# A decoder layer on eight cores: sums of squares of q and k in two f32r parts, one product for the attention sum, x's sum three slices later

## What was changed

The squares of k and q are split as the down weights are: ScalarE copies them to f32r (high part), VectorE subtracts (low part), and TensorE multiplies a matrix of ones in f32r by both parts. Two q tiles go into one product of 260 columns; k gets a 258th column of zeros. The second pair of q tiles is summed inside the next convolution tile. GpSimd adds the two pair sums of the attention squares itself, so that one f32 product is left of two. The sum for x moves from slice 1 to slice 4 of tile V. The x1g tile takes the place of xg.

```diff
@@ buffers @@
-        k_sq = sbuf("k_sq", [P, KW])
+        k_sq = sbuf("k_sq", [P, KW + 1])
+        k_sq_hi = sbuf("k_sq_hi", [P, KW + 1], F32R)
+        k_sq_lo = sbuf("k_sq_lo", [P, KW + 1], F32R)
+        q_sq_hi = sbuf("q_sq_hi", [P, GROUP, FW], F32R)
+        q_sq_lo = sbuf("q_sq_lo", [P, GROUP, FW], F32R)
+        head_ones_r = sbuf("head_ones_r", [P, P], F32R)
-        x1g = sbuf("x1g", [P, KT, FW])
+        x1g = xg[:, :, 0:FW]
@@ gpsimd @@
+            pool.wait_ge(set_up, 3)
+            pool.memset(k_sq[:, KW:KW + 1], 0.0).then_inc(set_up, 1)
...
+            def join_attn_pairs():
+                pool.wait_ge(attn_added, 2)
+                pool.tensor_tensor(a_pair[:, 0, :], a_pair[:, 0, :], a_pair[:, 1, :], ALU.add).then_inc(attn_added, 1)
...
                     for g in range(2):
                         add_attn_squares(g)
+                    join_attn_pairs()
@@ scalar @@
-            act.wait_ge(set_up, 3)
+            act.wait_ge(set_up, 4)
+            act.activation(head_ones_r[:, :], head_ones[:, :], ACT.Copy).then_inc(head_ones_rounded, 1)
...
-            act.activation(k_sq[:, :], k_raw[:, :], ACT.Square).then_inc(k_squared, 1)
+            act.activation(k_sq[:, 0:KW], k_raw[:, :], ACT.Square).then_inc(k_squared, 1)
+            act.wait_ge(k_squared, 1)
+            act.activation(k_sq_hi[:, :], k_sq[:, :], ACT.Copy).then_inc(qk_sq_hi, 1)
...
                 act.activation(q_sq[:, j, :], q_raw[:, j, :], ACT.Square).then_inc(q_squared, 1)
+                if j % 2 == 1:
+                    act.wait_ge(q_squared, j + 1)
+                    act.activation(q_sq_hi[:, j - 1:j + 1, :], q_sq[:, j - 1:j + 1, :], ACT.Copy).then_inc(qk_sq_hi, 1)
...
-            for j in range(GROUP):
-                act.wait_ge(qk_summed, j + 2)
-                src = SC[j + 1] if j < 3 else MISC
-                rsqrt_ln(ln_q[:, j, :], src[:, 0:FW], HD, qk_ln)
+            for i in range(2):
+                act.wait_ge(qk_summed, i + 2)
+                rsqrt_ln(ln_q[:, 2 * i:2 * i + 2, :], SC[i + 1][:, 0:2 * FW].rearrange("p (j t) -> p j t", t=FW), HD, qk_ln)
@@ tensor @@
             def sum_squares(k):
-                if k == 1:
+                if k == 4:
                     pe.wait_ge(x_added, KT // 2)
                     pe.matmul(MISC[:, 0:KW], ones[:, :], x_sum[:, :], start=True, stop=True).then_inc(x_summed, 1)
...
-            pe.wait_ge(k_squared, 1)
-            pe.matmul(SC[0][:, 0:KW], head_ones[:, :], k_sq[:, :], start=True, stop=True).then_inc(qk_summed, 1)
-            for j in range(GROUP):
-                pe.wait_ge(q_squared, j + 1)
...
-                pe.matmul((SC[j + 1] if j < 3 else MISC)[:, 0:FW], head_ones[:, :], q_sq[:, j, :],
-                          start=True, stop=True).then_inc(qk_summed, 1)
-            project(conv_tile(0, 1))
+            pe.wait_ge(head_ones_rounded, 1)
+            pe.wait_ge(qk_sq_hi, 1)
+            pe.wait_ge(qk_sq_lo, 1)
+            for i, part in enumerate((k_sq_hi, k_sq_lo)):
+                mm = pe.matmul(SC[0][:, 0:KW + 1], head_ones_r[:, :], part[:, :], start=i == 0, stop=i == 1)
+            mm.then_inc(qk_summed, 1)
+
+            def sum_q_pair(p):
+                pe.wait_ge(qk_sq_hi, p + 2)
+                pe.wait_ge(qk_sq_lo, p + 2)
+                for i, part in enumerate((q_sq_hi, q_sq_lo)):
+                    mm = pe.matmul(SC[p + 1][:, 0:2 * FW], head_ones_r[:, :],
+                                   part[:, 2 * p:2 * p + 2, :].rearrange("p j t -> p (j t)"), start=i == 0, stop=i == 1)
+                mm.then_inc(qk_summed, 1)
+
+            def sum_last_pair(k):
+                if k == 2:
+                    sum_q_pair(1)
+
+            sum_q_pair(0)
+            project(conv_tile(0, 1), sum_last_pair)
...
-            for g in range(2):
-                pe.wait_ge(attn_added, g + 1)
-                mm = pe.matmul(SC[1][:, 0:FW], ones[:, :], a_pair[:, g, :], start=g == 0, stop=g == 1)
-            mm.then_inc(attn_summed, 1)
+            pe.wait_ge(attn_added, 3)
+            pe.matmul(SC[1][:, 0:FW], ones[:, :], a_pair[:, 0, :], start=True, stop=True).then_inc(attn_summed, 1)
@@ vector @@
+            def q_rest(p):
+                pair = slice(2 * p, 2 * p + 2)
+                dve.wait_ge(qk_sq_hi, p + 2)
+                dve.tensor_tensor(q_sq_lo[:, pair, :], q_sq[:, pair, :], q_sq_hi[:, pair, :].bitcast(F32),
+                                  ALU.subtract).then_inc(qk_sq_lo, 1)
+
             take(TILE_K, k_raw[:, :], r_x[:, :])
             take(TILE_V, vT[:, :], r_x[:, :])
+            dve.wait_ge(qk_sq_hi, 1)
+            dve.tensor_tensor(k_sq_lo[:, :], k_sq[:, :], k_sq_hi[:, :].bitcast(F32), ALU.subtract).then_inc(qk_sq_lo, 1)
             for j in range(GROUP):
                 take(TILE_Q + j, q_raw[:, j, :], r_x[:, F0:KW])
+                if j == 2:
+                    q_rest(0)
+            q_rest(1)
```

More of the change, by code:

```diff
@@ L231, in build @@
         q_squared = sem("q_squared")
+        qk_sq_hi = sem("qk_sq_hi")
+        qk_sq_lo = sem("qk_sq_lo")
+        head_ones_rounded = sem("head_ones_rounded")
         qk_summed = sem("qk_summed")
@@ L382, in _ @@
                 act.activation(q_sq[:, j, :], q_raw[:, j, :], ACT.Square).then_inc(q_squared, 1)
+                if j % 2 == 1:
+                    act.wait_ge(q_squared, j + 1)
+                    act.activation(q_sq_hi[:, j - 1:j + 1, :], q_sq[:, j - 1:j + 1, :], ACT.Copy).then_inc(qk_sq_hi, 1)
             act.wait_ge(qk_summed, 1)
             rsqrt_ln(ln_k[:, :], SC[0][:, 0:KW], HD, qk_ln)
-            for j in range(GROUP):
-                act.wait_ge(qk_summed, j + 2)
-                src = SC[j + 1] if j < 3 else MISC
-                rsqrt_ln(ln_q[:, j, :], src[:, 0:FW], HD, qk_ln)
+            for i in range(2):
+                act.wait_ge(qk_summed, i + 2)
+                rsqrt_ln(ln_q[:, 2 * i:2 * i + 2, :], SC[i + 1][:, 0:2 * FW].rearrange("p (j t) -> p j t", t=FW), HD, qk_ln)
             act.wait_ge(qk_ln, 1)
             rsqrt_exp(r_k[:, :], ln_k[:, :], qk_rms)
-            act.wait_ge(qk_ln, 1 + GROUP)
+            act.wait_ge(qk_ln, 3)
             rsqrt_exp(r_q[:, :, :], ln_q[:, :, :], qk_rms)
@@ L560, in _ @@
             project(conv_tile(0, 0))
-            pe.wait_ge(set_up, 3)
-            pe.wait_ge(k_squared, 1)
-            pe.matmul(SC[0][:, 0:KW], head_ones[:, :], k_sq[:, :], start=True, stop=True).then_inc(qk_summed, 1)
-            for j in range(GROUP):
-                pe.wait_ge(q_squared, j + 1)
-                if j == 3:
-                    pe.wait_ge(v_out, 1)
-                pe.matmul((SC[j + 1] if j < 3 else MISC)[:, 0:FW], head_ones[:, :], q_sq[:, j, :],
-                          start=True, stop=True).then_inc(qk_summed, 1)
-            project(conv_tile(0, 1))
+            pe.wait_ge(head_ones_rounded, 1)
[16 more added lines that the diff above has]
+            project(conv_tile(0, 1), sum_last_pair)
             project(conv_tile(0, 2))
```

## What the kernel has to compute

```python
def rms_norm(x, w):
    y = x * lax.rsqrt(jnp.mean(x * x, axis=-1, keepdims=True) + EPS)
    return y * w

h = rms_norm(x, attn_norm_w)                       # x is 1024 x 1024
q, k, v, bg, cg, u = split(h @ w_in)               # 8x64, 2x64, 2x64, 512, 512, 512
q = rms_norm(q per head, q_norm_w); k = rms_norm(k per head, k_norm_w)
attn = sliding_window_attention(q, k, v, sinks)    # window 128
conv = bg * causal_dwconv3(cg * u, conv_mix_w)
mix = concat(rms_norm(attn, ...), rms_norm(conv, ...))
x = x + mix @ w_out
h = rms_norm(x, ffn_norm_w)
up = causal_dwconv3(h @ w_up, ffn_conv_w)
g, uu = split(up)
x = x + (silu(g) * uu) @ w_down
```

## The kernel as it stood

| | us |
|---|---|
| median of 3 runs (lowest, highest) | 186.34 (186.15, 186.44) |
| profiled execution's own time | 186.01 |
| its span, first to last instruction, slowest core | 184.2 |
| spans of the eight cores | 183.0 to 184.2 |
| TensorE matmul busy (PE) | 177.2 (96%) |
| VectorE busy (DVE) | 122.0 (66%) |
| ScalarE busy (ACT) | 61.6 (33%) |
| GpSimd busy (POOL) | 9.0 (5%) |

### Profiler output for the unedited kernel

One profiled execution on the slowest core, in us unless ns is written; L12 is line 12 of the kernel. 1 busy time (PEld: TensorE's weight loads), 2 busy tenths in 40 slices (PEclk: granted clock), 3 DMA queues, 4 the chain that ended last, 5 costly groups with the idle time before them and its releaser, 6 DMA issues.

```text
span 184.2 us, 3528 instructions; the slowest of 8 cores (183.0 to 184.2 us)
## 1 busy us (share of the span) xinstructions
PE 177.2 (96%) x1367; PEld 165.7 (90%) x1367; DVE 122.0 (66%) x358; ACT 61.6 (33%) x140; POOL 9.0 (5%) x28
## 2 busy tenths in 40 slices
PE   7769999999999999999999999999999999999993
PEld 7539999799799999999999999999999999999981
DVE  0272114898142320799999999888888888898853
ACT  2222224285322133633444433332223333323130
POOL 1000000000010273000000000000000000000000
PEclk9999999999999999999999999999999999999999
DMA  4999999999999289999999999998989999400003
GB/s 121 264 319 323 343 331 342 359 327 354 338 324 327 123 294 313 310 345 320 329 350 347 329 349 345 315 338 299 333 326 285 302 295 338 167 0 0 4 0 114
DMA packets 7935, 50.38 MB, mean 274 GB/s; under 512 B 880, under 2 KB 1264, under 8 KB 2160
## 3 DMA queue, kind: packets, MB, share of 16 engines
q1 hardware_dynamic: 7632, 49.82, 81.0%
q10 hardware_dynamic: 288, 0.35, 0.5%
HBM read 49.64 MB, written 0.52 MB: 272 GB/s over the span
## 4 chain that ended last, share of the span: by engine, by line
PE 91%; DMA 5%; DVE 1%; SPq 1%; issue 0%; DVEq 0%
PE bank L498 68%; PE bank L676 17%; DMA head<-x_and_k 5%; PE bank L534 1%; PE bank L580 1%; PE bank L523 1%; DVE xsq L714 1%; PE bank L569 0%; PE bank L689 0%; SPq L298 0%; PE bank L547 0%; PE bank L587 0%; PE bank L625 0%; DVE x_sum L724 0%; PE bank L564 0%
## 5 line engine op out<-in xcount | busy, mean ns | idle before, releaser
L498 PEld LDWEIGHTS bank<-x1g,ring 128*128 128x128 f32 x704 | 81.9, 190 | 1.7
L498 PE MATMUL bank<-x1g,ring 128*128 128x130 f32 x704 | 82.2, 274 | 0.0
L498 PE MATMUL bank<-xg,ring 128*128 128x132 f32 (+2 forms) x272 | 34.3, 283 | 0.0
L498 PEld LDWEIGHTS bank<-xg,ring 128*128 128x128 f32 x272 | 32.4, 190 | 1.6 <-issue 0.8
L881 DVE TENSOR_TENSOR wd_lo<-ring,wd_hi 128x1024 fp32r<-128x1024 f32 x22 | 26.8, 1219 | 3.5 <-ACT wd_hi L464 3.5
L464 ACT ACTIVATE wd_hi<-ring 128x1024 fp32r<-128x1024 f32 x22 | 22.9, 1046 | 0.0
L477 ACT ACTIVATE act_hi<-gated 128x128 fp32r<-128x128 f32 x22 | 6.9, 312 | 36.8 <-DVE gated L890 36.8
L676 PE MATMUL bank<-wd_hi,act_hi 128*128 128x512 f32 x44 | 19.1, 434 | 0.0
L475 ACT ACTIVATE silu_g<-acc_g 128x128 f32<-128x128 f32 x22 | 6.9, 312 | 32.1 <-DVE acc_g L874 32.1
L676 PE MATMUL bank<-wd_lo,act_hi 128*128 128x512 f32 x44 | 17.4, 395 | 0.0
L676 PE MATMUL bank<-wd_hi,act_lo 128*128 128x512 f32 x44 | 17.3, 393 | 0.0
(11 more groups left out here) (118 smaller groups left out, 125.5 us busy)
## 6 DMA issues: line engine op xcount, KB each, us to landing
ring<-weights SPq DMA_DIRECT2D x45, 1024.0 KB, 10.0
head<-x_and_k SPq DMA_DIRECT2D x3, 385.0 KB, 8.1
ring<-v_tile SPq DMA_DIRECT2D x1, 512.0 KB, 10.1
head<-x_and_k_first SPq DMA_DIRECT2D x1, 389.0 KB, 4.7
const_sb<-const SPq DMA_DIRECT2D x1, 256.5 KB, 12.7
out_rows<-prob ACTq DMA_DIRECT2D x1, 256.0 KB, 2.1
out_rows<-prob SPq DMA_DIRECT2D x2, 128.0 KB, 1.8
coef_sb<-coef ACTq DMA_DIRECT2D x1, 86.0 KB, 4.9
```

Of the source, the lines that this page charges most:

```text
L498: mm = pe.matmul(out, k_weights(k) if in_head else w[:, (t * KT + k) * P:(t * KT + k + 1) * P], rhs(k), start=k == 0, stop=k == KT - 1)
```

## Expected

TensorE was taken to bound the kernel, matmuls busy 177.2 of 184.2 us. Savings of 0.35 + 0.19 + 0.41 + 0.07 = 1.0 us, less about 0.1 for switches, gave 185.4 us, between 184.9 and 186.1.

## Measured

New time over old: 0.9923, so faster.

| | before | changed |
|---|---|---|
| median of 9 runs, us | 186.34 | 185.22 |
| ratio of the runs, 95% interval | 1 | 0.9923 (0.9902 to 0.9945) |
| profiled execution's own time, us | 186.01 | 185.22 |
| its span on the slowest core, us | 184.2 (core 7) | 183.4 (core 2) |
| mean span of the eight cores, us | 183.49 | 182.49 |

The kernel is faster by 0.77%, which is 1.43 us of 186.34, with an interval from 1.02 to 1.83.

A forecast was written before the change was run, and what follows sets the result against it.

The forecast's parts named there:

- four terms: Savings before 55 us: x sum's wait 0.35, k sum 0.19, q sums 0.41, attention sum 0.07 us; sum 1.0.
- TensorE bounds the kernel: Waits run through TensorE from 14 to 181 us; a microsecond removed before 55 us should reach the end.
- The sums of k and q: Sums of squares in f32r: k from 0.43 to 0.24 us, q from 0.89 to 0.48; 0.19 and 0.41 saved.
- The rival, that a short f32r product costs its single duration: Six unpipelined products of about 0.4 us take 2.4 for 1.32; kernel ends near 187.1; slower given 0.06.
- The x sum saves its 0.35 us of waiting: TensorE idles 0.35 us at 13.8 us; three slices later x_sum is long there and the whole wait goes.
- The later r_x and the splitting meet slack: r_x has slack in the tiles behind; q's split ends at 26.6 us, second pair wanted near 27.1.
- The join on GpSimd: Attention sum halves, saving 0.22 us; join ends near 51.9, a new wait of about 0.15, so 0.07 stays.
- 0.1 us for switches between f32 and f32r: Estimated cost of about 0.1 us for added format switches inside a tile, taken off the 1.0 us.

## Review

### Why the prediction was right, and the term that it lacked

The forecast was 185.4 us, 0.9 us faster: four terms of 1.0 in sum, less 0.1 for switches between number formats. The whole change measured 1.43 us (1.02 to 1.83), of 186.34. The main cause is less work and waiting of TensorE on the path that ends last: 0.61 us in the sums of squares of q and k, 0.35 in the wait before x's sum, 0.04 in the attention sum. The term that the forecast lacked is 0.4 us in the channel mixer, which comes from where tiles lie in SBUF. Together 1.40.

**TensorE bounds the kernel, so what is taken from it early reaches the end.** Right. From the first score product on, the kernel before and the changed one take the same time in every stretch but for the attention sum and the channel mixer, and no stretch gave the gain back.

**The sums of k and q go from 1.32 us to about 0.72.** Right: 0.70 in the chain of waits of the changed kernel. The stretch that holds them fell from 12.50 to 11.89 us, and by as much with the f32r sums alone, the x sum, the join and x1g's layout taken back. That kernel took 0.9957 of the time before (0.9929 to 0.9985), 0.80 us less, of which 0.61 is this term and about 0.15 a shift of tiles that it kept (the last paragraph of this section). The estimate by columns from the 512-column product (0.23 us) held at 260: products start 0.12 us apart. The rival, that a short f32r product costs its single duration, fell: the durations are 0.28 to 0.37 us, but they overlap. An f32 product of 130 columns is recorded as two instructions 0.112 us apart, 0.22 us in all; one f32r product of 260 columns takes 0.12. The Trainium skill, "FP8 and Floating Point Precision", TensorE Precision Notes, has true FP32 as four passes through the array. The trace agrees in proportion: four times 130 columns in 0.22 us are 0.43 ns a column, 260 columns once in 0.12 us are 0.45.

**The x sum saves its 0.35 us of waiting.** Right, on average. Moved alone to slice 4, it made the stretch around it 5.79 us for 6.15, means of eight cores. On single cores the wait is anything from 0 to 0.65 us: it shrinks where V starts late, because its weights came late (two cores of the kernel before) or because the granted clock had fallen in tile K (one core). The slowest core of the profile happened to show the mean. The time of that kernel, 0.9986 (0.9962 to 1.0009), is too blurred to show it alone.

**The later r_x and the splitting meet slack.** Right. vT (V with r_x, the factor made from x's sum, applied) was out a microsecond before it was transposed, and the second pair's low part 0.9 us before its product. On two cores of the changed kernel that had started V early, the q tiles lost 0.06 and 0.28 us in a stop that the profile leaves without a releaser. It was their weights: the last piece landed at 19.19 and 19.56 us, and TensorE's wait for them ended 0.03 us later. A core that runs ahead of the weights loses part of the gain again.

**The join on GpSimd, which halves the attention sum's work on TensorE, keeps 0.07 us of its 0.22, the rest going in a new wait of 0.15.** Nearly right: the stretch ahead of the sum grew by 0.08 us and the one that begins with it fell by 0.12, so 0.04 stays and the wait costs 0.18. GpSimd's second pair sum ends at 50.81, the join at 51.31, and TensorE loads weights at 51.36. An addition moved off TensorE at a point where its input is just ready buys almost nothing.

**0.1 us for switches between f32 and f32r.** Not there, and no run shows such a cost: f32r products put between f32 ones show no gap in the chain (0.23 or 0.24 us for each two).

**What failed: the sum looked only at what the change does before 55 us.** It gave no term to x1g's move into xg, nor to the other tiles that move with it. In the mixer a step of two up tiles and one down row, 38 TensorE instructions, takes 4973.3 ns before and 4953.3 after, and there are 22 of them, so 0.4 us. Two edits to the kernel before, neither of which touches an instruction's work, give it in parts: x1g at 1028 bytes from slice to slice instead of 520, all else in place, 4960.0 ns; an unused buffer of 2624 bytes ahead of the later tiles, 4966.7. The changed kernel with x1g packed again has 4966.7. The parts add up: 13.3 + 6.7 = 20.0. The first lies mostly in the up products, which read x1g (3469 ns of the step before, 3459 with 1028 bytes); the second lies in the six f32r products of the down row (1504 ns before, 1497 with the buffer), whose operands are among the tiles moved. What rule of addresses lies under it stays open. At 528 bytes, with the tiles behind 64 bytes higher, the step is 4960.0 as well, with the passes nearly alike (111 or 112 ns), where 520 bytes gave a repeating 110, 112, 115, 111. The Trainium skill, "SBUF — State Buffer", Specifications (TRN2), gives SBUF cachelines of 16 bytes. This case's patterns fit it in part, repeating every two slices at 520 bytes (8 modulo 16) and every four at 1028 (4 modulo 16), but that 1028 bytes is as fast as the aligned 528 does not follow from it. The later tiles all moved by a multiple of 64 bytes, so their 6.7 ns are not of that kind; which operand of the down row gives them wasn't tried.

### What to carry to other kernels

Where TensorE is busy throughout, a small f32 product in two f32r parts of two tiles each costs half, if the engines that split have slack; 260 columns cost what their share of 512 says. When a change declares, drops or aliases buffers, compare a late steady loop as well, step by step: the move of the tiles gave 0.4 of the 1.4 us here, and a dummy buffer tells the one from the other. Cut the cores' traces at the same instructions before comparing; the spans of single cores differ by more than such changes are worth.

### What the runs showed of the hardware that was not expected

The interval of TensorE's passes depends on where its operands lie in SBUF, by 1 to 5 ns of 110, the step being the same on all eight cores to 0.1 ns: f32 passes of 130 columns average 111.9 ns at 520 bytes per slice and 111.6 at 528 (3469 and 3460 ns for 31). The f32r products of 512 columns shift too, by 7 ns in a row of six. The four lengths of the step differ by 6.7 ns each time.

On single cores TensorE's granted clock fell while the input was still arriving, and came back. Columns: window, its length, busy (instructions) of PE, PEld, DVE, ACT, POOL, granted clock, DMA share, GB/s; this is the slowest core of the changed kernel.

```profile
5.00:10.00 5.00, 3.29 (x14) 1.98 (x13) 1.83 (x5) 1.27 (x2) 0.00 (x0) 1.00 1.00 261
10.00:15.00 5.00, 4.12 (x11) 3.37 (x12) 2.40 (x6) 0.83 (x2) 0.00 (x0) 0.66 0.93 304
15.00:20.00 5.00, 5.00 (x36) 4.67 (x36) 1.91 (x5) 2.00 (x5) 0.00 (x0) 1.00 1.02 347
```

A mean of 0.66 is a stretch partly at 1.2 GHz and partly at 2.4. The clock fell at 11.4 us, inside the second window. Until then TensorE had worked in pieces between arrivals, 3.29 of the 5 us of the first window, with stops of 1.25 and 1.05 us just before the fall. From V's first product to the x sum this core took 2.99 us where the others took 1.76 to 1.85, and so it became the slowest, although it had not been the last to start V. It happens in both kernels (another core of the kernel before had 0.79 there), and is part of why single times scatter by more than the parts of this change are worth.
